# MoE tokens gathered by indirect DMA and expert outputs added to DRAM rows by accumulating DMA

## The chip, the cores and the metric

One core of one Trainium2 chip runs the kernel. The metric is device time in microseconds, the median of several runs. Engines are named as in the profile: PE (TensorE) with its weight loads PEld, DVE (VectorE), ACT (ScalarE), POOL (GpSimd) and SP (SyncE); a q behind a name is that engine's DMA queue.

## What is computed

A trunk of two layers on 256 tokens of 1024 float32 values. Each layer has a token mixer and a channel mixer; the second layer's channel mixer is a mixture of 8 experts of width 3584, two for each token.

```
def swiglu(h, w1, w3, w2):
    return (jax.nn.silu(h @ w1) * (h @ w3)) @ w2

def moe_ffn(h, router, we1, we3, we2):
    logits = (h @ router).astype(jnp.float32)
    top_vals, top_idx = lax.top_k(logits, TOP_K)
    top_w = jax.nn.softmax(top_vals, axis=-1)
    combine = jnp.sum(jax.nn.one_hot(top_idx, N_EXPERTS, dtype=jnp.float32) * top_w[..., None], axis=-2)
    ...
    for e in range(N_EXPERTS):
        out = out + combine[..., e:e + 1] * swiglu(h, we1[e], we3[e], we2[e])
    return out
```

## The kernel before

Every engine has a program of its own, written by hand, and semaphores between them; nothing else sets the order. An engine works through its program in order, so an instruction that waits holds back all behind it.

**Weights.** They come in units of 1 MB, in the order of use. SP loads a unit into one of six raw slots (`load`) once the low half of the unit six before has been made. ACT makes its high half (`hi`, w_hi, line 444), DVE its low half, raw minus high (`lo`, w_lo, line 708). There are three slots for the halves: `hi` of a unit waits until PE has done with the unit three before. PE multiplies in three passes, high by high, high by low and low by high (`product`, lines 1112 to 1114).

**An item** is an expert with up to 128 of its tokens; here there are eight. Its width is worked off in seven chunks of 512. A chunk has six units: two each of w1, w3 (1024 rows to 512 columns) and, a chunk behind, w2 (512 rows to 1024 columns). PE does up_w1, up_w3 with the transposes of the chunk before (`g_transposes`, line 1275) between w3's two units, then `down` for the chunk before. The chunks from 2 on are a loop.

**Tokens.** `routing` on DVE finds each token's two experts, their weights and, counted over tokens, its place in each expert's list; `route` holds place and weight. `select` (line 984) takes the columns of one expert into `cur` and builds `sel`, a 0/1 matrix of tokens by places, by comparing places with a row of numbers (line 995). PE gathers: `gather` (line 1355) multiplies h by `sel`, which gives the chosen rows, transposed, in two PSUM banks; ACT and DVE split them into actT_hi and actT_lo (lines 646, 1001). At the other end PE transposes `sel` (line 1412), ACT copies that to `selT`, and `scatter` (line 1394) multiplies it with the split output y_hi, y_lo; DVE adds the product, times each token's weight, to x (`add_back`, line 1019).

**Order at an item's end** (`body` with `following`): the next item's gather stands on PE ahead of the last `down`, and this item's scatter between the next item's w1 and w3. DVE selects the next item's tokens at the end of chunk 1, ahead of the loop over chunks 2 to 6. POOL does nothing in this part. `for_items` runs this for seven items in a loop, then the last item without a following one, then items that an expert with more than 128 tokens would need.

Of the kernel before, what the change touches and what calls it, by code (L numbers as in the profile page):

```python
# [23 lines left out]
P = 128  # L24
# [21 lines left out]
def trunk(nc, ins, out):  # L46
# [57 lines left out]
    moe_down = ins["l1_moe_w2"].rearrange("e (k p) n -> e p k n", p=P)  # L104

    with ExitStack() as ctx:
        def sb(name, shape, dt=F32):
# [54 lines left out]
        total = sb("total", [TT])  # L162
        route = sb("route", [E, 2 * TT])
        place = sb("place", [TT, E])
# [5 lines left out]
        items = sb("items", [1 + 2 * E], I32)  # L170
        cur = sb("cur", [2 * TT])
        cur_weight = sb("cur_weight", [TT])
# [5 lines left out]
        gT_hi, gT_lo = branch_hi[0], branch_lo[0]  # L178
        y_hi, y_lo = (m[1].rearrange("p c n -> p (c n)") for m in (branch_hi, branch_lo))

        ps = ctx.enter_context(nc.psum_tensor("ps", [P, 8, BANK], F32))
# [64 lines left out]
        items_ready = sem("items_ready")  # L246
        cur_ready = sem("cur_ready")
        sel_ready = sem("sel_ready")
        gather_done = sem("gather_done")
# [19 lines left out]
        RESIDUALS = 3  # L269
        COUNT_BANK = 6  # L270
        scatter_banks = ((2, 3), (5, 7))

        block = ctx.enter_context(nc.Block())

        def moe_unit(kind, i, c, u):


            if kind != "down":
                at = u + (0 if kind == "w1" else 2)
                return Unit(MOE0 + at, i) if isinstance(c, int) and c == 0 else Unit(MOE0 - 2 + at, i, c)  # L280
            if isinstance(c, int) and c == MOE_CHUNKS:
                return Unit(MOE0 + 6 * MOE_CHUNKS - 2 + u, i)
            return Unit(MOE0 + 2 + u, i, c)

        def items_of(eng):
# [76 lines left out]
        def _(eng):  # L362
# [20 lines left out]
            done(eng.iota(iota_e[:, :], [[1, E]], base=0, channel_multiplier=0, allow_small_or_imprecise_dtypes=True))  # L383
            done(eng.iota(iota_s[:, :], [[1, SEQ]], base=0, channel_multiplier=0, allow_small_or_imprecise_dtypes=True))
            eng.memset(mean_of[:, :], 1.0 / C).then_inc(consts_ready, 1)
            eng.memset(ones[:, :], 1.0).then_inc(consts_ready, 1)
# [27 lines left out]
            for l in range(2):  # L414
                if l:
                    lo(Unit(LAYER_UNITS + 1))
                load_gain(eng, 2 * l + 1)

                if l:
                    eng.wait_ge(lnsilu_ready, NC * l)  # L420
                for n in range(ACT_TAPS):
                    c = DVE_TILES + n % (NC - DVE_TILES)
                    acc = conv_a[:, c, :]
                    if n < NC - DVE_TILES:
                        eng.wait_ge(tap_ready, ACT_TAPS * l + n + 1)
                        eng.tensor_scalar(acc, tap(n), params[l][:, BIAS + c:BIAS + c + 1], None,
                                          ALU.add).then_inc(tap_added, 1)
                    else:
                        eng.wait_ge(tap_added, ACT_TAPS * l + n + 1 - (NC - DVE_TILES))
                        eng.wait_ge(tap_ready, ACT_TAPS * l + n + 1)  # L430
                        eng.tensor_tensor(acc, acc, tap(n), ALU.add).then_inc(tap_added, 1)  # L431
                if l == 0:
                    lo(Unit(MIX_UNITS + 1))
                load_gain(eng, 2 * l + 2)


        @block.scalar
        def _(eng):
# [203 lines left out]
            def gathered_hi(i):  # L642

                for b in range(2):
# [3 lines left out]
                                         ACT.Copy).then_inc(hsel_hi_ready, 1)  # L648

            def y_high(i):  # L650

                eng.wait_ge(unit_done, moe_unit("down", i, MOE_CHUNKS, 1).n + 1)
                for b in range(2):
                    nc.scalar.activation(y_hi[:, BANK * b:BANK * (b + 1)], ps[:, b, :],
                                         ACT.Copy).then_inc(y_hi_ready, 1)
# [5 lines left out]
            def body(i, following):  # L661
# [7 lines left out]

                eng.wait_ge(selT_done, i + 1)  # L670
                nc.scalar.activation(selT[:, :], ps[:, 5, 0:SEQ], ACT.Copy).then_inc(selT_ready, 1)
                with eng.Fori(2, MOE_CHUNKS) as c:
# [6 lines left out]
                else:  # L679
# [3 lines left out]
                    for u in range(2):  # L683
                        hi(moe_unit("w1", j, 0, u))
                    y_high(i)
                    up(j, 0, 2)

            n = for_items(eng, start, body, 3)
            for t in range(TT):
                eng.wait_ge(x_ready, n * 4 + (4 * RESIDUALS - 2 * (TT - 1 - t)))  # L690
                norm(4, t)
# [3 lines left out]
        def _(eng):  # L695
# [231 lines left out]
            def routing():  # L927
# [33 lines left out]
                done(v.tensor_scalar(route[:, :, 0:TT].rearrange("p e t -> p t e"), place[:, :, :], -1.0, None, ALU.add))  # L961

            def overflow():

# [18 lines left out]
            def select(i, e, group, read_by=None):  # L983
# [3 lines left out]
                if read_by is not None:  # L987
                    eng.wait_ge(cur_ready, read_by * 2 + 2)
                nc.vector.tensor_copy(cur[:, :].rearrange("p (a n) -> p a n", a=1),
                                      route[:, bass.ds(e, 1), :]).then_inc(cur_ready, 1)  # L990
                eng.wait_ge(cur_ready, i * 2 + 1)
                if read_by is not None:
                    eng.wait_ge(selT_done, read_by + 1)
                for t in range(TT):
                    nc.vector.tensor_scalar(sel[:, t, :], iota_s[:, P * group:P * group + P], cur[:, t:t + 1], None,
                                            ALU.is_equal).then_inc(sel_ready, 1)

            def gathered_lo(i):
# [6 lines left out]
            def y_low(i):  # L1005

                for b in range(2):
                    part = slice(BANK * b, BANK * (b + 1))
                    eng.wait_ge(y_hi_ready, i * 2 + b + 1)
                    nc.vector.tensor_tensor(y_lo[:, part], ps[:, b, :], y_hi[:, part],  # L1010
                                            ALU.subtract).then_inc(y_lo_ready, 1)

            def add_back(i, t):

                eng.wait_ge(cur_ready, i * 2 + 2)
                for b in range(2):
                    eng.wait_ge(scatter_done, i * 4 + 2 * t + b + 1)
                    part = x[:, t, BANK * b:BANK * (b + 1)]
# [10 lines left out]
            def start(i, prepared):  # L1029
# [4 lines left out]
                if isinstance(i, int):  # L1034
                    lo(Unit(MOE0 + 2))
                    overflow()
                first_g(i, up(i, 0, prepared))
# [6 lines left out]
            def body(i, following):  # L1044
# [8 lines left out]

                eng.wait_ge(x_ready, i * 4 + 4 * RESIDUALS)
                nc.vector.tensor_copy(cur_weight[:, :], cur[:, TT:2 * TT]).then_inc(cur_ready, 1)
                if following is not None:
                    select(*following(), read_by=i)
                with eng.Fori(2, MOE_CHUNKS) as c:
                    chunk(c)
# [7 lines left out]
                else:  # L1067
                    j = following()[0]
                    lo(moe_unit("down", i, MOE_CHUNKS, 1))
                    gathered_lo(j)  # L1070
                    up(j, 0, 0, 2)
                    y_low(i)
                    up(j, 0, 2, 3)
                    add_back(i, 0)
                    n = up(j, 0, 3)
                    add_back(i, 1)
                    first_g(j, n)

# [19 lines left out]
            norm_block(3, 5, MOE0)  # L1098
            routing()
            for_items(eng, start, body, 3)  # L1100
            for t in range(TT):
# [4 lines left out]
        def _(eng):  # L1106
# [242 lines left out]
            def gather(i, b):  # L1349
# [7 lines left out]
                last.then_inc(gather_done, 1)  # L1357

            def g_of(i, c):
                return i * MOE_CHUNKS + (c + GDENSE)  # L1360
# [25 lines left out]
            def scatter(i):  # L1386

                eng.wait_ge(selT_ready, i + 1)
                for t in range(TT):
                    for b in range(2):  # L1390
                        if t == 0:
                            eng.wait_ge(y_lo_ready, i * 2 + b + 1)
                        for y in (y_hi, y_lo):
# [4 lines left out]
            def start(i, prepared):  # L1398
                gather(i, 0)
                gather(i, 1)  # L1400
                eng.wait_ge(hsel_lo_ready, i * 2 + 2)
                up_w1(i, 0)
                if isinstance(i, int):
# [3 lines left out]
            def body(i, following):  # L1407
                up_w1(i, 1)
                up_w3(i, 1)
                eng.wait_ge(x_ready, i * 4 + 4 * RESIDUALS)  # L1410
                for t in range(TT):
                    last = nc.tensor.transpose(ps[:, 5, P * t:P * t + P], sel[:, t, :], ident[:, :])
                last.then_inc(selT_done, 1)
                down(i, 1, True)
                with eng.Fori(2, MOE_CHUNKS) as c:
                    up_w1(i, c)
# [6 lines left out]
                else:  # L1423
# [3 lines left out]
                    g_transposes(g_of(i, MOE_CHUNKS - 1), 1, BANK, None)  # L1427
                    gather(j, 0)
                    gather(j, 1)
                    down(i, MOE_CHUNKS, False, True)  # L1430
                    eng.wait_ge(hsel_lo_ready, j * 2 + 2)
                    up_w1(j, 0)
                    scatter(i)
                    up_w3(j, 0)

            eng.wait_ge(pool_step, 2)
# [24 lines left out]
```

## Time and profile before

| | us |
|---|---|
| median of 3 runs | 1603.99 |
| lowest and highest of them | 1601.82, 1604.07 |
| span of the profiled execution | 1601.7 |
| PE busy in it | 1514.8 |
| DVE busy | 1294.4 |
| ACT busy | 1009.2 |
| POOL busy | 155.0 |

The span runs from the first to the last instruction of one execution. A row of the timeline gives start, length, engine, line, operation, operands and how many instructions in a row it merges; in brackets stand the idle time ahead of it and what ended that. The ends of matmuls are modelled, so one row's length is more than the distance to the next.

### The profile page before, as it was taken

To read this page: it belongs to the slowest core of one execution; us is meant where nothing else is said; L and a number is where in the kernel's file an instruction comes from. 1 tells how busy PE (TensorE), PEld (TensorE's weight loads), DVE (VectorE), ACT (ScalarE), POOL (GpSimd) and SP (SyncE) were. 2 spreads that over 40 slices of the span, in tenths; PEclk is the share of its full clock that TensorE was granted. 3 is DMA by queue.
4 is the path that set the end of the run, shared out by engine and by line. 5 is a ranking of instruction groups with operands and counts; after the bars stand their busy time and mean duration, and the time that the engine had idled before them with its cause. 6 is when DMAs were issued, how large, how long until landed. Compare 5 with 4: busy or idle time off the path is not lost.

```text
span 1601.7 us, 19865 instructions
## 1 busy us (share of the span) xinstructions
PE 1514.8 (95%) x6922; PEld 1246.7 (78%) x6922; DVE 1294.4 (81%) x1018; ACT 1009.2 (63%) x830; POOL 155.0 (10%) x158
## 2 busy tenths in 40 slices
PE   7968999999986979999999999999999999999996
PEld 5856778887865768887887887888888888888885
DVE  5799755446599778889889889888888888888886
ACT  4674344434674537777767767767776776776774
POOL 2690100001294000000000000000000000000000
PEclk9988999999997979999999999999999999999999
DMA  9434465564533539999999998999999999999992
GB/s 350 153 105 158 157 198 184 197 195 146 184 132 105 184 105 332 377 347 332 385 349 339 375 368 314 370 378 320 365 371 324 363 369 325 363 377 318 366 377 103
DMA packets 189416, 446.91 MB, mean 279 GB/s; under 512 B 7136, under 2 KB 9232, under 8 KB 189376
## 3 DMA queue, kind: packets, MB, share of 16 engines
q1 hardware_dynamic: 188448, 444.10, 77.9%
q0 software_dynamic: 928, 2.28, 0.4%
q8 instruction: 25, 0.41, 0.1%
q14 instruction: 15, 0.12, 0.0%
HBM read 445.30 MB, written 1.05 MB: 279 GB/s over the span
## 4 chain that ended last, share of the span: by engine, by line
PE 76%; DVE 16%; issue 4%; ACT 3%; DVEq 0%; DMA 0%; SPq 0%; ACTq 0%
PE ps L1112 24%; PE ps L1114 24%; PE ps L1113 24%; DVE w_lo L708 6%; DVE conv_a L793 4%; PE ps L1355 2%; PE ps L1275 2%; ACT w_hi L444 2%; DVE x L1019 1%; DVE h L729 1%; DVE conv_b L822 1%; PE ps L1164 1%; DVE newton L723 0%; DMA gain<-in_l_norm 0%; ACT h L452 0%
## 5 line engine op out<-in xcount | busy, mean ns | idle before, releaser
L708 DVE TENSOR_TENSOR w_lo<-raw,w_hi 128x2048 fp32r<-128x2048 f32 x419 | 961.4, 2305 | 230.2 <-ACT w_hi L444 228.8
L444 ACT ACTIVATE w_hi<-raw 128x2048 fp32r<-128x2048 f32 x421 | 805.4, 1916 | 251.9 <-PE ps L1114 250.2
L1112 PE MATMUL ps<-w_hi,actT_hi 128*128 128x512 f32 (+1 forms) x1440 | 573.3, 398 | 50.4 <-DVE w_lo L708 45.4
L1114 PE MATMUL ps<-w_hi,actT_lo 128*128 128x512 f32 (+1 forms) x1440 | 563.8, 392 | 0.0
L1113 PE MATMUL ps<-w_lo,actT_hi 128*128 128x512 f32 (+1 forms) x1440 | 563.2, 391 | 0.0
L1112 PEld LDWEIGHTS ps<-w_hi,actT_hi 128*128 128x128 f32 x1440 | 274.2, 190 | 116.0 <-DVE w_lo L708 55.3
L1114 PEld LDWEIGHTS ps<-w_hi,actT_lo 128*128 128x128 f32 x1440 | 273.9, 190 | 57.6
L1113 PEld LDWEIGHTS ps<-w_lo,actT_hi 128*128 128x128 f32 x1440 | 274.4, 191 | 53.5
L1112 PE MATMUL ps<-w_hi,branch_hi 128*128 128x512 f32 x600 | 236.0, 393 | 3.6 <-DVE w_lo L708 2.2
L1113 PE MATMUL ps<-w_lo,branch_hi 128*128 128x512 f32 x600 | 233.9, 390 | 0.0
L1114 PE MATMUL ps<-w_hi,branch_lo 128*128 128x512 f32 x600 | 233.8, 390 | 0.0
L1112 PEld LDWEIGHTS ps<-w_hi,branch_hi 128*128 128x128 f32 x600 | 112.6, 188 | 30.9 <-issue 2.5
L1114 PEld LDWEIGHTS ps<-w_hi,branch_lo 128*128 128x128 f32 x600 | 112.6, 188 | 24.1
L1113 PEld LDWEIGHTS ps<-w_lo,branch_hi 128*128 128x128 f32 x600 | 112.8, 188 | 21.3
L431 POOL TENSOR_TENSOR conv_a<-conv_a,h 128x256 f32<-128x256 f32 x120 | 126.2, 1090 | 0.0
L793 DVE SCALAR_TENSOR_TENSOR conv_a<-convin_a,params,conv_a 128x256 f32<-128x256 f32 x120 | 90.8, 822 | 0.0
L588 ACT ACTIVATE branch_hi<-ps 128x512 fp32r<-128x512 f32 (+1 forms) x68 | 39.7, 592 | 79.7 <-PE ps L1275 79.7
L582 ACT ACTIVATE gates<-ps 128x512 f32<-128x512 f32 (+1 forms) x68 | 39.7, 593 | 72.9 <-PE ps L1114 72.9
L498 ACT ACTIVATE h<-convin_a,params 128x256 f32<-128x256 f32 x124 | 58.5, 508 | 29.5 <-POOL conv_a L431 29.5
L902 DVE TENSOR_TENSOR branch_lo<-ps,branch_hi 128x512 fp32r<-128x512 f32 (+1 forms) x68 | 45.5, 676 | 20.0 <-ACT branch_hi L588 20.0
L895 DVE TENSOR_TENSOR a_tok<-ps,gates 128x512 f32<-128x512 f32 (+1 forms) x68 | 45.4, 675 | 3.5 <-PE ps L1114 3.5
L459 ACT ACTIVATE actT_hi<-ps 128x512 fp32r<-128x512 f32 x24 | 13.4, 596 | 48.3 <-PE ps L1164 48.3
(144 smaller groups left out, 529.1 us busy)
## 6 DMA issues: line engine op xcount, KB each, us to landing
raw<-in_l_moe_w SPq DMA_DIRECT2D x336, 1024.0 KB, 7.0
raw<-in_l_w_in SPq DMA_DIRECT2D x36, 1024.0 KB, 5.2
raw<-in_l_ffn_w SPq DMA_DIRECT2D x33, 1024.0 KB, 5.1
raw<-in_l_w_o SPq DMA_DIRECT2D x8, 1024.0 KB, 4.8
raw<-in_l_w_b SPq DMA_DIRECT2D x4, 1024.0 KB, 5.0
raw<-in_l_w_a SPq DMA_DIRECT2D x4, 1024.0 KB, 4.9
gain<-in_l_norm POOLq DMA_DIRECT2D x3, 512.0 KB, 4.8
x<-in_x SPq DMA_DIRECT2D x2, 512.0 KB, 5.8
```

What stands on the lines that cost most here:

```text
L431: eng.tensor_tensor(acc, acc, tap(n), ALU.add).then_inc(tap_added, 1)
L444: nc.scalar.activation(w_hi[u.split][:, :], raw[u.raw][:, :], ACT.Copy).then_inc(unit_hi, 1)
L498: nc.scalar.activation(tap(n), convin_a[:, c, k:k + SEQ], ACT.Copy, scale=params[l][:, k * NC + c:k * NC + c + 1]).then_inc(tap_ready, 1)
L582: nc.scalar.activation(silu[:, t, 0:width], ps[:, 4 + t, 0:width], ACT.Silu).then_inc(silu_ready, 1)
L588: nc.scalar.activation(gT_hi[:, 0:k, P * t:P * t + P], ps[:, 4 + t, 0:width].rearrange("p (k n) -> p k n", k=k), ACT.Copy).then_inc(gT_hi_ ...
L708: nc.vector.tensor_tensor(w_lo[u.split][:, :], raw[u.raw][:, :], w_hi[u.split][:, :], ALU.subtract).then_inc(unit_lo, 1)
L793: ins_ = nc.vector.scalar_tensor_tensor(out=conv_a[:, c, :], in0=src, scalar=w, in1=conv_a[:, c, :], op0=ALU.mult, op1=ALU.add)
L895: nc.vector.tensor_tensor(g_tok[:, t, 0:width], ps[:, 6 + t, 0:width], silu[:, t, 0:width], ALU.mult).then_inc(g_ready, 1)
L902: nc.vector.tensor_tensor(gT_lo[:, 0:k, P * t:P * t + P], ps[:, 4 + t, 0:width].rearrange("p (k n) -> p k n", k=k), gT_hi[:, 0:k, P * t:P ...
L1112: mm(dst, act_hi, wh, start=start, stop=False)
L1113: mm(dst, act_hi, wl, start=False, stop=False)
L1114: return mm(dst, act_lo, wh, start=False, stop=stop)
```

## The change

The items 1 to 7 get their tokens, and the items 0 to 6 give their outputs back, through rows in DRAM. Item 0's tokens are gathered by PE as before, and item 7's outputs scattered by PE as before.

Two DRAM tensors are new: h_rows, a copy of h, and sum_rows, a copy of x; each has 128 spare rows behind the 256. POOL stores them after the mixer. For each item PE multiplies `sel` by two columns for each of the two token tiles (`slots`): the token's number less 256 less its place, and its weight. A place thus gets its token's row number, or a spare row if it is empty, and its weight; DVE puts them in slot_row and slot_weight. POOL then loads the next item's rows by an indirect DMA into hsel_tok (the space of v_tok), and PE only transposes them (`gather_rows`). At an item's end ACT copies the output out of PSUM times slot_weight (`y_weighted`), and POOL adds the rows to sum_rows by an indirect DMA that accumulates. Before the last item's scatter ACT loads x from sum_rows, after all seven have landed.

```diff
@@ tensors
+    h_rows = nc.dram_tensor("h_rows", [SEQ + P, D], F32, kind="Internal").ap()
+    sum_rows = nc.dram_tensor("sum_rows", [SEQ + P, D], F32, kind="Internal").ap()
...
-        route = sb("route", [E, 2 * TT])
+        route = sb("route", [E, 4 * TT])
...
@@ gpsimd
+            eng.wait_ge(x_ready, 4 * RESIDUALS)
+            for t in range(TT):
+                eng.dma_start(sum_rows[P * t:P * t + P, :], x[:, t, :]).then_inc(sum_landed, 16)
...
+            for i in range(E - 1):
+                eng.wait_ge(slots_ready, i + 2)
+                if i:
+                    eng.wait_ge(gather_done, 2 * (i + 1))
+                eng.indirect_dma_start(hsel_tok, None, h_rows[:, :],
+                                       bass.IndirectOffsetOnAxis(ap=slot_row[:, i + 1:i + 2].bitcast(mybir.dt.uint32), axis=0)
+                                       ).then_inc(hsel_landed, 16)
+                eng.wait_ge(y_ready, 2 * (i + 1))
+                eng.wait_ge(sum_landed, 16 * (SUM_STORES + i))
+                eng.indirect_dma_start(sum_rows[:, :], bass.IndirectOffsetOnAxis(ap=slot_row[:, i:i + 1].bitcast(mybir.dt.uint32), axis=0),
+                                       y_tok, None, compute_op=ALU.add).then_inc(sum_landed, 16)
@@ scalar, body
-                eng.wait_ge(selT_done, i + 1)
-                nc.scalar.activation(selT[:, :], ps[:, 5, 0:SEQ], ACT.Copy).then_inc(selT_ready, 1)
+                if following is None:
+                    if isinstance(i, int):
+                        eng.wait_ge(sum_landed, 16 * (SUM_STORES + E - 1))
+                        eng.dma_start(x[:, :, :], sum_rows[0:SEQ, :].rearrange("(t p) d -> p t d", p=P)
+                                      ).then_inc(x_ready, RELOAD)
+                    eng.wait_ge(selT_done, scattered(i) + 1)
+                    nc.scalar.activation(selT[:, :], ps[:, 5, 0:SEQ], ACT.Copy).then_inc(selT_ready, 1)
...
-                    y_high(i)
+                    y_weighted(i)
@@ vector
+            def slots(i):
+
+                eng.wait_ge(slots_done, i + 1)
+                nc.vector.tensor_copy(slot_weight[:, bass.ds(i, 1)], ps[:, SLOT_BANK, 1:2])
+                nc.vector.tensor_tensor(slot_row[:, bass.ds(i, 1)], slot_of[:, :], ps[:, SLOT_BANK, 0:1],
+                                        ALU.add).then_inc(slots_ready, 1)
@@ vector, body
-                eng.wait_ge(x_ready, i * 4 + 4 * RESIDUALS)
-                nc.vector.tensor_copy(cur_weight[:, :], cur[:, TT:2 * TT]).then_inc(cur_ready, 1)
-                if following is not None:
+                if following is None:
+                    eng.wait_ge(x_ready, i * 4 + (RELOADED - 4 * (E - 1)))
+                    nc.vector.tensor_copy(cur_weight[:, :], cur[:, TT:2 * TT]).then_inc(weight_ready, 1)
+                else:
                     select(*following(), read_by=i)
+                    slots(following()[0])
                 with eng.Fori(2, MOE_CHUNKS) as c:
                     chunk(c)
...
-                    up(j, 0, 0, 2)
-                    y_low(i)
-                    up(j, 0, 2, 3)
-                    add_back(i, 0)
-                    n = up(j, 0, 3)
-                    add_back(i, 1)
-                    first_g(j, n)
+                    first_g(j, up(j, 0))
@@ tensor
+            def gather_rows(i):
+
+
+                eng.wait_ge(hsel_landed, i * 16)
+                for b in range(2):
+                    for k in range(4 * b, 4 * b + 4):
+                        last = nc.tensor.transpose(ps[:, 2 + b, P * (k % 4):P * (k % 4) + P],
+                                                   hsel_tok[:, P * k:P * k + P], ident[:, :])
+                    last.then_inc(gather_done, 1)
+
+            def slots(i):
+
+                eng.wait_ge(sel_ready, i * TT + TT)
+                for t in range(TT):
+                    last = mm(ps[:, SLOT_BANK, 0:2], sel[:, t, :], cur[:, 2 * TT + 2 * t:2 * TT + 2 * t + 2],
+                              start=(t == 0), stop=(t == TT - 1))
+                last.then_inc(slots_done, 1)
@@ tensor, start
                 eng.wait_ge(hsel_lo_ready, i * 2 + 2)
+                if isinstance(i, int):
+                    slots(i)
                 up_w1(i, 0)
@@ tensor, body
-                eng.wait_ge(x_ready, i * 4 + 4 * RESIDUALS)
-                for t in range(TT):
-                    last = nc.tensor.transpose(ps[:, 5, P * t:P * t + P], sel[:, t, :], ident[:, :])
-                last.then_inc(selT_done, 1)
+                if following is None:
+                    eng.wait_ge(x_ready, i * 4 + (RELOADED - 4 * (E - 1)))
+                    for t in range(TT):
+                        last = nc.tensor.transpose(ps[:, 5, P * t:P * t + P], sel[:, t, :], ident[:, :])
+                    last.then_inc(selT_done, 1)
                 down(i, 1, True)
+                if following is not None:
+                    slots(following()[0])
...
-                    gather(j, 0)
-                    gather(j, 1)
+                    gather_rows(j)
                     down(i, MOE_CHUNKS, False, True)
                     eng.wait_ge(hsel_lo_ready, j * 2 + 2)
                     up_w1(j, 0)
-                    scatter(i)
                     up_w3(j, 0)
+                    eng.wait_ge(y_ready, i * 2 + 2)
```

Left out are the buffers, the semaphores, two constants from POOL, `slots_of` (two DVE operations at the end of `routing` that write the columns for `slots`) and the counts of semaphores in functions that now run for one item alone.

On DVE in the middle of an item, between the last product of chunk 1 (a_tok) and the low half of the first w1 unit of chunk 2, the order before was:

```order
L989 ISA [waits cur_ready]
L989 COPY cur<-route 128x4
L991 ISA
L995 TENSOR_SCALAR sel<-iota_s,cur 128x128 [waits selT_done,cur_ready]
L995 TENSOR_SCALAR sel<-iota_s,cur 128x128
L1058 UNCONDITIONAL_BRANCH
L1058 ISA
L707 ISA [waits raw_landed5]
L708 TENSOR_TENSOR w_lo<-raw,w_hi 128x2048 [waits unit_hi]
```

And in the changed kernel:

```order
L1063 COPY cur<-route 128x8
L1067 TENSOR_SCALAR sel<-iota_s,cur 128x128 [waits cur_ready]
L1067 TENSOR_SCALAR sel<-iota_s,cur 128x128
L1073 ISA [waits slots_done]
L1073 COPY slot_weight<-ps 128x1
L1074 REGISTER_ALU
L1074 TENSOR_TENSOR slot_row<-slot_of,ps 128x1
L1140 UNCONDITIONAL_BRANCH
L1140 ISA
L772 ISA [waits raw_landed5]
L773 TENSOR_TENSOR w_lo<-raw,w_hi 128x2048 [waits unit_hi]
```

A wait for PE's slots (slots_done) and two operations of one column now stand between the selectors and the low half. On PE that result stands behind the whole of `down(i, 1)` and directly ahead of w1 of chunk 2 in the changed kernel:

```order
L1190 MATMUL ps<-w_lo,branch_hi 128x512
L1191 MATMUL ps<-w_hi,branch_lo 128x512
L1448 ISA
L1450 MATMUL ps<-cur,sel 128x2 [waits sel_ready]
L1450 MATMUL ps<-cur,sel 128x2
L1515 UNCONDITIONAL_BRANCH
L1515 ISA
L1189 MATMUL ps<-w_hi,actT_hi 128x512 [waits unit_lo]
```

Before, the last two of the 24 products of `down` were followed by the branch and w1 at once. On PE at the end of an item, between the last transposes and the last `down`, the order before was:

```order
L1275 MATMUL ps<-ident,a_tok 128x128 [waits g_ready]
L1275 MATMUL ps<-ident,a_tok 128x128 x3
L1352 ISA
L1355 MATMUL ps<-sel,h 128x128 [waits sel_ready]
L1355 MATMUL ps<-sel,h 128x128 x15
L1366 REGISTER_ALU [waits gT_lo_ready]
L1112 MATMUL ps<-w_hi,branch_hi 128x512 [waits unit_lo]
```

And in the changed kernel:

```order
L1352 MATMUL ps<-ident,a_tok 128x128 [waits g_ready]
L1352 MATMUL ps<-ident,a_tok 128x128 x3
L1439 REGISTER_ALU
L1442 MATMUL ps<-ident,v_tok 128x128 [waits hsel_landed]
L1442 MATMUL ps<-ident,v_tok 128x128 x7
L1461 REGISTER_ALU [waits gT_lo_ready]
L1189 MATMUL ps<-w_hi,branch_hi 128x512 [waits unit_lo]
```

Sixteen products with the selector have become eight transposes of gathered rows.

## Rows read from the trace of the kernel before

**Rows 1.** The page's first line.

```profile
span 1601.7 us, 19865 instructions
```

**Rows 2.** By stretch: PE, PEld, DVE, ACT, POOL busy, clock, DMA share, GB/s.

```profile
840.00:980.00 140.00, 139.15 (x641) 114.50 (x640) 123.88 (x80) 100.56 (x70) 0.00 (x0) 1.00 0.98 349
980.00:1120.00 140.00, 139.52 (x646) 115.08 (x646) 123.35 (x81) 100.96 (x70) 0.00 (x0) 1.00 0.98 355
```

**Rows 3.** Timeline, PE, one expert boundary to the second w2.

```profile
956.94 0.60 PE L1275 MATMUL ps<-ident,a_tok 128*128 128x128 f32 x4
957.37 3.74 PE L1355 MATMUL ps<-sel,h 128*128 128x128 f32 x32
960.86 0.48 PE L1112 MATMUL ps<-w_hi,branch_hi 128*128 128x512 f32 x1
...
966.44 0.39 PE L1112 MATMUL ps<-w_hi,actT_hi 128*128 128x512 f32 x1
...
971.89 0.39 PE L1394 MATMUL ps<-branch_hi,selT 128*128 128x512 f32 x1
...
973.75 0.39 PE L1112 MATMUL ps<-w_hi,actT_hi 128*128 128x512 f32 x1
...
979.73 0.50 PE L1112 MATMUL ps<-w_hi,actT_hi 128*128 128x512 f32 x1 [0.38 <-DVE w_lo L708]
...
991.34 0.48 PE L1112 MATMUL ps<-w_hi,branch_hi 128*128 128x512 f32 x1
```

**Rows 4.** Timeline, DVE, the same boundary.

```profile
958.20 0.69 DVE L902 TENSOR_TENSOR branch_lo<-ps,branch_hi 128x512 fp32r<-128x512 f32 x1 [1.74 <-ACT branch_hi L588]
960.00 2.29 DVE L708 TENSOR_TENSOR w_lo<-raw,w_hi 128x2048 fp32r<-128x2048 f32 x1 [1.11 <-ACT w_hi L444]
962.21 1.28 DVE L1001 TENSOR_TENSOR actT_lo<-ps,actT_hi 128x512 fp32r<-128x512 f32 x2
963.58 4.58 DVE L708 TENSOR_TENSOR w_lo<-raw,w_hi 128x2048 fp32r<-128x2048 f32 x2
...
972.55 1.41 DVE L1019 SCALAR_TENSOR_TENSOR x<-ps,cur_weight,x 128x512 f32<-128x512 f32 x2 [0.69 <-PE ps L1394]
```

**Rows 5.** Timeline, ACT, the same boundary.

```profile
958.07 1.90 ACT L444 ACTIVATE w_hi<-raw 128x2048 fp32r<-128x2048 f32 x1
```

**Rows 6.** Timeline, DVE and PE, the same expert's second w1.

```profile
994.86 4.49 DVE L708 TENSOR_TENSOR w_lo<-raw,w_hi 128x2048 fp32r<-128x2048 f32 x2
...
996.71 0.39 PE L1114 MATMUL ps<-w_hi,branch_lo 128*128 128x512 f32 x1
997.20 0.50 PE L1112 MATMUL ps<-w_hi,actT_hi 128*128 128x512 f32 x1
```

**Rows 7.** Timeline, DVE, a small copy out of PSUM in the routing.

```profile
583.70 0.17 DVE L936 COPY logits<-ps 128x8 f32<-128x8 f32 x1 [1.05 <-PE ps L1334]
```

**Rows 8.** PE behind idle gaps in the mixers: timeline, and by stretch.

```profile
457.74 0.50 PE L1112 MATMUL ps<-w_hi,actT_hi 128*128 128x512 f32 x1 [2.28 <-DVE w_lo L708]
473.78 0.50 PE L1112 MATMUL ps<-w_hi,actT_hi 128*128 128x512 f32 x1 [2.31 <-DVE w_lo L708]
...
501.20 0.79 PE L1112 MATMUL ps<-w_hi,actT_hi 128*128 128x512 f32 x1 [12.04 <-DVE w_lo L708]
...
458.70:462.10 3.40, 3.40 (x10) 2.67 (x9) 3.40 (x5) 2.30 (x6) 3.40 (x5) 0.51 0.92 306
473.80:477.20 3.40, 3.40 (x15) 2.82 (x16) 3.40 (x5) 1.85 (x5) 3.40 (x5) 1.00 0.60 204
...
501.20:506.50 5.30, 5.30 (x13) 4.13 (x14) 5.30 (x11) 0.00 (x0) 0.00 (x0) 0.50 0.62 198
```

**Rows 9.** Transfers: loads of 1 MB, who waited, POOL's 512 KB, rate by slice.

```profile
DMA to landing us min/median/max: 4.7/6.8/16.9
...
  ACT w_hi L444: 1.7, 1
...
gain<-in_l_norm POOLq DMA_DIRECT2D x3, 512.0 KB, 4.8
...
GB/s 350 153 105 158 157 198 184 197 195 146 184 132 105 184 105 332 377 347 332 385 349 339 375 368 314 370 378 320 365 371 324 363 369 325 363 377 318 366 377 103
```

More of the change, by code:

```diff
@@ L162, in trunk @@
         total = sb("total", [TT])
-        route = sb("route", [E, 2 * TT])
+        route = sb("route", [E, 4 * TT])
+        token_of = sb("token_of", [TT])
+        slot_of = sb("slot_of", [1])
+        slot_row = sb("slot_row", [E], I32)
+        slot_weight = sb("slot_weight", [E])
         place = sb("place", [TT, E])
@@ L170, in trunk @@
         items = sb("items", [1 + 2 * E], I32)
-        cur = sb("cur", [2 * TT])
+        cur = sb("cur", [4 * TT])
         cur_weight = sb("cur_weight", [TT])
@@ L179, in trunk @@
         y_hi, y_lo = (m[1].rearrange("p c n -> p (c n)") for m in (branch_hi, branch_lo))
+        hsel_tok = v_tok.rearrange("p t n -> p (t n)")
+        y_tok = b_tok.rearrange("p t n -> p (t n)")
         ps = ctx.enter_context(nc.psum_tensor("ps", [P, 8, BANK], F32))
@@ L247, in trunk @@
         cur_ready = sem("cur_ready")
+        weight_ready = sem("weight_ready")
+        slots_done = sem("slots_done")
+        slots_ready = sem("slots_ready")
+        h_stored = sem("h_stored")
+        sum_landed = sem("sum_landed")
+        hsel_landed = sem("hsel_landed")
+        y_ready = sem("y_ready")
         sel_ready = sem("sel_ready")
@@ L270, in trunk @@
         COUNT_BANK = 6
+        SLOT_BANK = 7
+        SUM_STORES = TT + 1
+        RELOAD = 32
+        RELOADED = 4 * RESIDUALS + RELOAD
         scatter_banks = ((2, 3), (5, 7))
@@ L283, in moe_unit, with scattered @@
             return Unit(MOE0 + 2 + u, i, c)
+        def scattered(i):
+            return i - (E - 1)
         def items_of(eng):
@@ L384, in _ @@
             done(eng.iota(iota_s[:, :], [[1, SEQ]], base=0, channel_multiplier=0, allow_small_or_imprecise_dtypes=True))
+            done(eng.iota(token_of[:, :], [[P, TT]], base=-SEQ, channel_multiplier=1, allow_small_or_imprecise_dtypes=True))
+            done(eng.iota(slot_of[:, :], [[1, 1]], base=SEQ, channel_multiplier=1, allow_small_or_imprecise_dtypes=True))
             eng.memset(mean_of[:, :], 1.0 / C).then_inc(consts_ready, 1)
@@ L434, in _ @@
                 load_gain(eng, 2 * l + 2)
+            eng.wait_ge(x_ready, 4 * RESIDUALS)
+            for t in range(TT):
+                eng.dma_start(sum_rows[P * t:P * t + P, :], x[:, t, :]).then_inc(sum_landed, 16)
+            eng.dma_start(sum_rows[SEQ:SEQ + P, :], x[:, 0, :]).then_inc(sum_landed, 16)
+            for t in range(TT):
+                eng.wait_ge(h_ready, 3 * TT + t + 1)
+                eng.dma_start(h_rows[P * t:P * t + P, :], h[:, t, :]).then_inc(h_stored, 16)
+            eng.dma_start(h_rows[SEQ:SEQ + P, :], h[:, 0, :]).then_inc(h_stored, 16)
+            eng.wait_ge(h_stored, 16 * (TT + 1))
+            for i in range(E - 1):
[9 more added lines that the diff above has]
+                                       y_tok, None, compute_op=ALU.add).then_inc(sum_landed, 16)
         @block.scalar
@@ L648, in gathered_hi, with y_weighted @@
                                          ACT.Copy).then_inc(hsel_hi_ready, 1)
+            def y_weighted(i):
+                eng.wait_ge(unit_done, moe_unit("down", i, MOE_CHUNKS, 1).n + 1)
+                eng.wait_ge(sum_landed, 16 * SUM_STORES + i * 16)
+                eng.wait_ge(slots_ready, i + 1)
+                for b in range(2):
+                    nc.scalar.activation(y_tok[:, BANK * b:BANK * (b + 1)], ps[:, b, :], ACT.Copy,
+                                         scale=slot_weight[:, bass.ds(i, 1)]).then_inc(y_ready, 1)
             def y_high(i):
@@ L689, in _ @@
             for t in range(TT):
-                eng.wait_ge(x_ready, n * 4 + (4 * RESIDUALS - 2 * (TT - 1 - t)))
+                eng.wait_ge(x_ready, n * 4 + (RELOADED - 4 * (E - 1) - 2 * (TT - 1 - t)))
                 norm(4, t)
@@ L961, in routing, with slots_of @@
                 done(v.tensor_scalar(route[:, :, 0:TT].rearrange("p e t -> p t e"), place[:, :, :], -1.0, None, ALU.add))
+            def slots_of():
+                v = nc.vector
+                parts = route[:, :, 2 * TT:4 * TT].rearrange("p e (t a) -> p e t a", a=2)
+                done(v.tensor_tensor(parts[:, :, :, 0], token_of[:, :].rearrange("p (a t) -> p a t", a=1).to_broadcast([P, E, TT]),
+                                     route[:, :, 0:TT], ALU.subtract))
+                done(v.tensor_copy(parts[:, :, :, 1], route[:, :, TT:2 * TT]))
             def overflow():
@@ L987, in select @@
                 if read_by is not None:
-                    eng.wait_ge(cur_ready, read_by * 2 + 2)
+                    eng.wait_ge(slots_done, read_by + 1)
                 nc.vector.tensor_copy(cur[:, :].rearrange("p (a n) -> p a n", a=1),
                                       route[:, bass.ds(e, 1), :]).then_inc(cur_ready, 1)
-                eng.wait_ge(cur_ready, i * 2 + 1)
-                if read_by is not None:
-                    eng.wait_ge(selT_done, read_by + 1)
+                eng.wait_ge(cur_ready, i + 1)
                 for t in range(TT):
@@ L1008, in y_low @@
                     part = slice(BANK * b, BANK * (b + 1))
-                    eng.wait_ge(y_hi_ready, i * 2 + b + 1)
+                    eng.wait_ge(y_hi_ready, scattered(i) * 2 + b + 1)
                     nc.vector.tensor_tensor(y_lo[:, part], ps[:, b, :], y_hi[:, part],
@@ L1013, in add_back @@
             def add_back(i, t):
-                eng.wait_ge(cur_ready, i * 2 + 2)
+                eng.wait_ge(weight_ready, scattered(i) + 1)
                 for b in range(2):
-                    eng.wait_ge(scatter_done, i * 4 + 2 * t + b + 1)
+                    eng.wait_ge(scatter_done, scattered(i) * 4 + 2 * t + b + 1)
                     part = x[:, t, BANK * b:BANK * (b + 1)]
@@ L1099, in _ @@
             routing()
+            slots_of()
             for_items(eng, start, body, 3)
@@ L1357, in gather @@
                 last.then_inc(gather_done, 1)
+            def gather_rows(i):
+                eng.wait_ge(hsel_landed, i * 16)
+                for b in range(2):
+                    for k in range(4 * b, 4 * b + 4):
[8 more added lines that the diff above has]
+                last.then_inc(slots_done, 1)
             def g_of(i, c):
@@ L1386, in scatter @@
             def scatter(i):
-                eng.wait_ge(selT_ready, i + 1)
+                eng.wait_ge(selT_ready, scattered(i) + 1)
                 for t in range(TT):
@@ L1391, in scatter @@
                         if t == 0:
-                            eng.wait_ge(y_lo_ready, i * 2 + b + 1)
+                            eng.wait_ge(y_lo_ready, scattered(i) * 2 + b + 1)
                         for y in (y_hi, y_lo):
@@ L1401, in start @@
                 eng.wait_ge(hsel_lo_ready, i * 2 + 2)
+                if isinstance(i, int):
+                    slots(i)
                 up_w1(i, 0)
@@ L1409, in body @@
                 up_w3(i, 1)
-                eng.wait_ge(x_ready, i * 4 + 4 * RESIDUALS)
-                for t in range(TT):
-                    last = nc.tensor.transpose(ps[:, 5, P * t:P * t + P], sel[:, t, :], ident[:, :])
-                last.then_inc(selT_done, 1)
+                if following is None:
+                    eng.wait_ge(x_ready, i * 4 + (RELOADED - 4 * (E - 1)))
+                    for t in range(TT):
+                        last = nc.tensor.transpose(ps[:, 5, P * t:P * t + P], sel[:, t, :], ident[:, :])
+                    last.then_inc(selT_done, 1)
                 down(i, 1, True)
+                if following is not None:
+                    slots(following()[0])
                 with eng.Fori(2, MOE_CHUNKS) as c:
```

## Prediction

> **What bounds the kernel now.** I read the page's totals first, then busy time by stretch, then the timeline of one expert on TensorE, VectorE and ScalarE, then the DMA views. The expert stage runs from about 590 to 1590 us. In it TensorE is busy 139.15 to 139.52 of 140 us at full clock, VectorE some 124, and the DMA share stands at 0.98 [rows 2]. So TensorE sets the pace, with VectorE close behind and the transfers close behind that. I write w1a, w1b, w3a, w3b and w2a, w2b for the two halves (units of 1 MB, 12 matmuls each here) of an expert's three weights in a chunk. A unit goes raw, then ScalarE's high half, then VectorE's low half, then TensorE; there are three slots for the halves, so VectorE is never more than two or three units ahead. Matmuls follow each other every 0.227 us (960.86 to 966.44 is 24 of them and one restart gap of 0.09 [rows 3]), 2.73 us for a unit, against 2.29 us for a low half [rows 4].
>
> One expert boundary shows where TensorE waits for VectorE. The chain there is: transposes of the last product at 956.94, ScalarE's next high half at 958.07 [rows 5], VectorE's low half of the last w2b 960.00 to 962.29, the low halves of the gathered rows at 962.21 (1.28 us), the next expert's w1a low half 963.58 to 965.87 [rows 4]. TensorE begins that w1a at 966.44 [rows 3]: only 0.5 us later than this chain allows.
>
> **The change, part by part, on that boundary.** Times go on from the row at 956.94.
>
> The gather on TensorE goes: 32 records from 957.37 to 960.86, 3.49 us [rows 3]. In its place stand 8 transposes; four took 956.94 to 957.37, so 8 take 0.87 and end at 958.24. But the 2.6 us are not gained. w2a needs the low half of the last product, ready at 958.89 [rows 4]; it ends 961.8; w2b waits for its low half until 962.29, ends 965.08; w1a waits until 965.87. TensorE starts w1a at 965.93 in place of 966.44: **0.5 us gained**, the rest is the chain above, which the change doesn't touch.
>
> The scatter's 8 matmuls go, 971.89 to 973.75: 1.86 us. With them go VectorE's four adds to x (two pairs of 1.41 us [rows 4]) and two subtractions. These made VectorE late for the w1a of the second chunk, where TensorE's start-to-start time is 0.77 and not 0.23 [rows 3]: another 0.54 us. Without them VectorE's low halves run on from 963.58, each behind its high half; by my count the one that was late is ready at 976.4, and TensorE wants it at 976.8. The two selector transposes and their restart gap go too, 0.2. So w2(1), which now starts at 991.34, starts at about 988.3: **3.1 us gained** in all, and its last matmul moves from 996.71 [rows 6] to 993.6.
>
> The addition that costs stands right behind it. After w2(1) TensorE computes the slots (two small matmuls, four records at 3.49/32 = 0.11 us: 0.44 us). VectorE, in its queue, waits for that result, does two operations of one column, and only then splits w1a and w1b of the next chunk. Before, it went from the selectors straight to w1a's low half, 994.86 to about 997.1, and TensorE began at 997.20, already waiting for it [rows 6]. There is no spare time to hide the new wait. Now: slots begin 993.8, the last record begins 994.15 and is out about 0.26 later, 994.4; two operations at 0.17 [rows 7] and their handovers end at 994.85; the low half ends at 997.14; TensorE begins at 997.2. The stall is 2.8 us idle, and w1a begins when it does now. **Gain and stall cancel: 0.0 us an expert, seven times.** Bounds: small operations at half or double their price change the stall by -0.4 to +0.6 us; a boundary that gains only the scatter's 1.86 us leaves +1.2. That is -3 to +8 us in all; I take 0, as each term has its row.
>
> What doesn't cancel is the clock. Six idle gaps of TensorE of 2.26 to 2.31 us stand in the mixers (one is at 457.74). Behind four of them (from 83.3, 107.2, 458.7, 482.6) the granted clock is 0.50 for about 3.4 us, behind two it stays at 1.00 [rows 8]. At 0.50 a matmul takes 0.43 us and not 0.227, so 3.4 us lose 1.6. A gap of 2.8 us should be no kinder: I take five of seven, at 1.5 each since some of the slow stretch falls into the gap: **+7.5 us** (0 to 11). No row before has such a gap within the expert stage.
>
> The last expert gets x back. ScalarE waits for all scatters and issues a load of 1 MB only after the first chunk's high halves, about when TensorE ends w3(1) (988 on this scale). TensorE waits for it ahead of the selector transposes and w2(1), VectorE ahead of its next low halves, ScalarE ahead of selT. Loads of 1 MB land 4.7 us after their issue at best, 6.8 in the median [rows 9]. I take 7.0, less the 0.26 us by which TensorE now waits at 997.20: **+6.7 us** (4.4 to 9). Behind a gap of 12.04 us the clock was 0.50 for 5.3 us [rows 8]; here that costs 5.3 x 0.47 = **+2.5** (0 to 3).
>
> At the first expert two VectorE operations lie ahead of the selectors and two matmuls ahead of w1: 0.4 + 0.5, about **+1.0** (0 to 2). Cut to nothing: the stores of x and h rows, about 3 MB on POOL's queue during the routing, when all raw slots are full; each gather, issued a hundred microseconds ahead; each scatter, whose rows nobody reads before the last expert. If that cover were gone, one transfer of 512 KB cost 4.8 us from POOL [rows 9].
>
> Sum: 0 + 7.5 + 6.7 + 2.5 + 1.0 = 17.7 us on a span of 1601.7 [rows 1], so 1619.4. The median of the runs, 1603.99, is 2.3 above that span (the lowest, 1601.82, is 0.1 above): 1621.7, in round numbers **1622**.
>
> **Rivals.** *The clock holds* at seven gaps of 2.8 us, as it did twice in six: without the 7.5 us, 1614.
>
> *The transfers become the bound.* An expert moves 42 units, 44.0 MB, in 124 us at 355 GB/s. The change adds 0.52 MB for a gather and 0.52 for a scatter, 1.05 if adding reads its target. If a share of 0.98 means that 2% are left, an expert needs 121.5 us for the weights and 3.0 to 4.4 for this: 0.5 to 1.9 us over, 3 to 13 in seven; with 8, 1630. Against it: a slice of the page moved 385 GB/s [rows 9], at which 45.6 MB take 118 us; and in the whole run high halves waited for loads 1.7 us, once [rows 9]. The Trainium skill (DMA: Bandwidth & Descriptors, Specifications) puts a core's share of HBM at about 358 GB/s; by that an expert would need 126 to 127 us, an estimate, and the sum would grow by 14 to 24 us. The trace's 385 GB/s is above it, and I go by the trace.
>
> *A late scatter.* y is ready at about 966.4 and ScalarE wants the last sum at 988.1: 21.7 us for rows added in DRAM, which no row prices. Twice POOL's 4.8 us is 9.6 and fits; the longest load took 16.9 us [rows 9]. If adding takes 30 us, TensorE waits 8 us more: 1630.
>
> *Faster:* the slots' wait is covered. If VectorE came out of it 2.3 us before TensorE ends w2(1), the 3.1 us would stay seven times: -21.7, no slow clock behind it, and +10.2 from the rest: 1592. For it: the removed matmuls are TensorE's own, and it is busy 139.5 of 140 us [rows 2]. Against: the wait is on a matmul queued behind w2(1) itself, and the low half is queued behind the wait.
>
> **How the numbers follow.** Forecast 0.60 (1622, from 1612 to 1633 by its bounds); clock holds 0.15 (1614); transfers 0.10 (1630); late scatter 0.07 (1630); covered wait 0.08 (1592). 1609 to 1636 leaves out the faster case, the lowest of the second and the highest of the third and fourth, together about 0.18. About 0.2%, 3 us, is what a measurement of this kernel can tell from no change. Faster takes the last case, 0.07 of its 0.08. Within 0.2% I put 0.07: the clock holds and the reload lands at its best. Slower: 0.86.
>
> **What would show it.** Right: in each of seven experts TensorE idle 2.5 to 3.1 us between the slots' matmuls and w1 of the second chunk, released by VectorE; w2(1) about 3 us nearer to the last product's transposes; 0.50 clock behind most of these gaps; one gap of 5 to 9 us in the last expert, released by a DMA. Wrong: w1a of an expert's first chunk well before 965.9 on this scale (the chain isn't the limit); high halves that wait for loads; a gap in the last expert much over 9 us; gaps at slots under 1 us.

## The result and the profile after

The changed kernel takes 1622.37 us in the median (1621.78 to 1622.45), the kernel before 1603.22 in the runs beside it: a ratio of 1.0123, 95% interval 1.0109 to 1.0137. It is slower by 19 us, and the forecast was 1622. The profiled spans are 1620.5 and 1601.7 us, 18.8 apart.

From the page:

```profile
PE 1500.6 (93%) x6716; PEld 1228.5 (76%) x6716; DVE 1269.2 (78%) x987; ACT 1007.3 (62%) x823; POOL 182.2 (11%) x180
```

PE is busy 14 us less and DVE 25 us less, and the span is longer all the same. So the totals don't tell; where the engines wait does. By stretch, against [rows 2] (PE, PEld, DVE, ACT, POOL busy, clock, DMA share, GB/s):

```profile
840.00:980.00 140.00, 134.79 (x598) 109.63 (x599) 117.39 (x71) 101.05 (x71) 5.29 (x3) 0.99 0.98 351
980.00:1120.00 140.00, 135.63 (x609) 111.13 (x609) 117.36 (x70) 99.83 (x68) 3.16 (x2) 0.99 1.00 359
```

PE, busy all but 0.5 to 0.9 us of 140 before, now idles 4.4 to 5.2. The expert boundary that [rows 3] show stands 7.36 us later here. PE first:

```profile
964.30 0.60 PE L1352 MATMUL ps<-ident,a_tok 128*128 128x128 f32 x4
964.73 1.04 PE L1442 MATMUL ps<-ident,v_tok 128*128 128x128 f32 x8
966.39 0.49 PE L1189 MATMUL ps<-w_hi,branch_hi 128*128 128x512 f32 x1 [0.62 <-DVE branch_lo L967]
969.71 0.50 PE L1189 MATMUL ps<-w_hi,branch_hi 128*128 128x512 f32 x1 [0.30 <-DVE w_lo L773]
973.11 0.50 PE L1189 MATMUL ps<-w_hi,actT_hi 128*128 128x512 f32 x1 [0.34 <-DVE w_lo L773]
992.30 0.60 PE L1352 MATMUL ps<-ident,a_tok 128*128 128x128 f32 x4
...
1000.69 0.40 PE L1191 MATMUL ps<-w_hi,branch_lo 128*128 128x512 f32 x1
1000.92 0.51 PE L1450 MATMUL ps<-cur,sel 128*128 128x2 f32 x4
1004.48 0.50 PE L1189 MATMUL ps<-w_hi,actT_hi 128*128 128x512 f32 x1 [3.05 <-DVE w_lo L773]
```

The gather's place is now 1.04 us long, and three short waits stand behind it, one for each link of the chain through ACT and DVE. At the end stands the wait that the forecast was about: 3.05 us for DVE. DVE in the same place:

```profile
998.38 0.48 DVE L1067 TENSOR_SCALAR sel<-iota_s,cur 128x128 f32<-128x128 f32 x2
1001.57 0.16 DVE L1073 COPY slot_weight<-ps 128x1 f32 x1 [2.71 <-PE ps L1450]
1001.68 0.15 DVE L1074 TENSOR_TENSOR slot_row<-slot_of,ps 128x1 f32 x1
1002.08 4.55 DVE L773 TENSOR_TENSOR w_lo<-raw,w_hi 128x2048 fp32r<-128x2048 f32 x2 [0.25 <-issue]
```

DVE has the selectors at 998.9 and then waits 2.71 us for two matmuls of 0.11 us a record, which PE does only behind w2(1). Then the low half runs, and PE waits for that. Each engine waits for the other in turn.

Behind the gap (by stretch, columns as above; a clock of 1.00 is 2.4 GHz, 0.50 is 1.2 GHz):

```profile
1005.00:1008.40 3.40, 3.40 (x9) 2.67 (x9) 3.40 (x2) 0.00 (x0) 0.00 (x0) 0.50 0.85 294
...
627.70:631.10 3.40, 3.40 (x15) 2.84 (x16) 3.40 (x2) 0.38 (x1) 0.85 (x1) 1.00 0.64 186
1505.90:1510.20 4.30, 4.27 (x11) 3.47 (x12) 1.50 (x2) 2.18 (x2) 0.00 (x0) 0.51 1.03 409
```

Six of the seven gaps (3.02 to 3.06 us) are followed by 3.4 us at a clock of 0.50; the first, at 627.7, is not. And the last expert's reload, on PE and on ACT with its DMA queue (ACTq):

```profile
1505.93 0.69 PE L1510 MATMUL ps<-ident,sel 128*128 128x128 f32 x2 [5.82 <-DMA x<-sum_rows]
...
1497.50 0.66 ACTq L733 DMA_DIRECT2D x<-sum_rows  x1
1497.90 1.91 ACT L495 ACTIVATE w_hi<-raw 128x2048 fp32r<-128x2048 f32 x1
```

Put side by side by the start of the last product's transposes in each chunk, the two timelines give the account (the middle of an expert runs from the transposes in its first chunk to those in its second, a boundary from those of its last product to those in the next expert's first chunk):

| part | us |
|---|---|
| up to the first expert's first chunk | +0.8 |
| middle of expert 0 (gap, clock stays at 1.00) | +3.0 |
| middle of experts 1 to 6 (gap, then half clock), 4.6 to 4.7 each | +27.9 |
| seven boundaries, -3.0 to -3.1 each | -21.6 |
| middle of the last expert (reload, then half clock) | +8.0 |
| small drift over the loops | +0.7 |
| sum | +18.8 |

The first row is not clear of chance variation. The eight runs whose programs agree up to there (this one, e1 to e6 and e8) reach those transposes at 612.4 to 615.8 us, the kernel before at 614.7.

### The profile page after: what moved, and what is told of

Same layout as the page of the kernel before. It is cut to its first block, busy times and chain, and to the rows that moved or that the text cites. A ratio compares the mean times of both kernels' runs of the same rounds, so it can differ in the third digit from the quotient of the medians.

```text
span 1620.5 us, 19424 instructions
## 1 busy us (share of the span) xinstructions
PE 1500.6 (93%) x6716; PEld 1228.5 (76%) x6716; DVE 1269.2 (78%) x987; ACT 1007.3 (62%) x823; POOL 182.2 (11%) x180
## 4 chain that ended last, share of the span: by engine, by line
PE 78%; DVE 15%; issue 3%; ACT 3%; DMA 1%; DVEq 0%; ACTq 0%; SPq 0%
PE ps L1189 25%; PE ps L1191 25%; PE ps L1190 25%; DVE w_lo L773 6%; DVE conv_a L858 4%; PE ps L1352 2%; ACT w_hi L495 2%; DVE h L794 1%; DVE actT_lo L1080 1%; DVE conv_b L887 1%; PE ps L1241 1%; DMA x<-sum_rows 1%; DVE newton L788 0%; DMA gain<-in_l_norm 0%; ACT h L503 0%
## 5 line engine op out<-in xcount | busy, mean ns | idle before, releaser
L459 POOL TENSOR_TENSOR conv_a<-conv_a,h 128x256 f32<-128x256 f32 x120 | 126.2, 1089 | 0.0
L484 POOL DMA_INDIRECT sum_rows<-b_tok,slot_row x7 | 15.1, 2156 | 679.0 <-ACT b_tok L707 679.0
```

## The experiments

Theory: a boundary gains 3.1 us and the gap takes it back; what is left is the low clock behind the gaps, the reload, and the start. The rivals are these: the transfers are the bound; PE's own work is the limit, so that what the gather saves counts in full; the low clock costs nothing.

**The slots taken a chunk later** (e1). VectorE's wait goes behind chunk 2, which is written out ahead of the loop for it; nothing else moves.

```diff
                     select(*following(), read_by=i)
+                    chunk(2)
                     slots(following()[0])
-                with eng.Fori(2, MOE_CHUNKS) as c:
+                with eng.Fori(2 if following is None else 3, MOE_CHUNKS) as c:
                     chunk(c)
```

> The changed kernel, but VectorE takes the slots' result (its wait and two operations) one chunk later, behind chunk 2, so that the low halves of the second w1 no longer queue behind it. Theory (the wait in VectorE's queue makes seven gaps of 3.05 us, and the low clock behind six of them costs 1.6 us each): the gaps shrink to about 0.4 us, the clock stays at 1.00 in the expert stage until the reload; 7 x 2.65 + 6 x 1.6 = 28 us less, about 1594, faster than the kernel before. Rival, transfers are the bound: an expert cannot take less than 124.5 to 126 us, so at most 0 to 10 us less, 1612 to 1622, and high halves wait for loads.

Measured: 1590.0 us, ratio to before 0.9924 (0.9907 to 0.9941). The order of two lines on one engine is worth 32 us and turns the change from a loss into a gain. All seven gaps are gone, and no low clock stands in the stage until the reload, at 1470. It is 4 us better than expected. In the spans it is 5 us better, and 2.4 us of that lie ahead of the experts, where the two programs do the same; the rest is that PE goes from the slots straight into w1, without the 0.4 us I had left it.

**The reload waited for at the end** (e2). PE and DVE drop their waits on x in the last expert's first chunk; the final adds wait instead. The lines at the top change alike on both engines.

```diff
                 if following is None:
-                    eng.wait_ge(x_ready, i * 4 + (RELOADED - 4 * (E - 1)))
+                    if not isinstance(i, int):
+                        eng.wait_ge(x_ready, i * 4 + (RELOADED - 4 * (E - 1)))
...
                 eng.wait_ge(weight_ready, scattered(i) + 1)
+                if isinstance(i, int):
+                    eng.wait_ge(x_ready, RELOADED)
```

> The changed kernel, but in the last expert x loaded from the summed rows is waited for only by the adds at the very end, not ahead of the selector transposes and the second chunk. Theory (the reload costs 5.8 us of idle TensorE and about 2 us of low clock behind it): 8 us less, about 1614.5; the seven gaps at the slots and their low clock stay. Rival, ScalarE's wait for the last scatter is what holds: no more than 1 us less, 1621 to 1623.

Measured: 1613.41 us, 1.0066 (1.0049 to 1.0082), 9 us under the changed kernel. The account has 8.0 for the reload, and e3 against e1 gives 7.8.

**Both** (e3).

> Both of the two preceding edits together. Theory: the two costs are independent, 28 + 8 = 36 us less than the changed kernel, about 1586, 1% faster than the kernel before; what is left against it is the start's 0.8 us. Rival, transfers are the bound: not below 1604.

Measured: 1582.25 us, 0.9868 (0.9852 to 0.9885): 40 us under the changed kernel, 1.3% faster than the one before. The two costs, 32 and 9, add up to within 1.3 us. Its middle by stretch:

```profile
840.00:980.00 140.00, 138.70 (x629) 113.82 (x629) 121.03 (x72) 104.02 (x70) 7.11 (x3) 1.00 1.01 369
980.00:1120.00 140.00, 138.71 (x633) 113.87 (x632) 121.76 (x75) 102.84 (x70) 4.96 (x2) 1.00 1.02 374
```

PE idles 1.3 us in 140, which is the three links of the boundary's chain. The transfers run at 369 to 374 GB/s; they had room.

**The gap filled** (e4). The wait stays; PE gets 12 matmuls to do in it, whose result nobody reads.

```diff
                     slots(following()[0])
+                    for _ in range(12):
+                        mm(ps[:, 5, :], gT_hi[:, 0, 0:P], y_hi[:, 0:BANK], start=True, stop=True)
```

> The changed kernel with 12 matmuls of 512 columns (into a bank nobody reads) behind the slots' matmuls, in the gap in which TensorE waits for VectorE: 12 x 0.227 = 2.7 us of work in 3.05 us of idle. The wait itself stays. Theory (six of the seven gaps are followed by 3.4 us at half clock that cost 1.6 us each): the clock stays at 1.00 there, 9.6 us less, about 1612.5. Rival, the low clock costs nothing because VectorE or the transfers set the pace behind the gap: 1620 to 1624.

Measured: 1611.42 us, 1.006 (1.0042 to 1.0078), 11 us under the changed kernel, with 84 matmuls more. PE in the gap:

```profile
997.00 0.51 PE L1450 MATMUL ps<-cur,sel 128*128 128x2 f32 x4
997.37 2.98 PE L1516 MATMUL ps<-branch_hi 128*128 128x512 f32 x12
1000.57 0.50 PE L1189 MATMUL ps<-w_hi,actT_hi 128*128 128x512 f32 x1 [0.21 <-DVE w_lo L773]
```

From the slots to w1 are 3.57 us, against 3.56 in the changed kernel: the wait is as long as it was. The clock stays at 1.00 from 597.6 to the reload. So the low clock has a price of its own, and it is TensorE's pace that counts behind the gap. Filling a wait with idle work is no cure, but it separates the wait from what follows it.

**The gather back on TensorE** (e5), in e3. POOL's gather goes with it, which the lines below leave out.

```diff
-                    gather_rows(j)
+                    gather(j, 0)
+                    gather(j, 1)
```

> The kernel of e3 (both waits moved later), but TensorE gathers by the selector matmul as before the change; only the scatter goes by DMA. Theory (at the boundary the chain from the last product's transposes through ScalarE and VectorE to the next w1a is the limit, so of the 2.6 us by which the gather is shorter only about 0.7 count): 7 x 0.7 = 5 us over e3, about 1587. Rival (TensorE's own work is the limit, all 2.6 us count): 18 us over, about 1600.

Measured: 1588.78 us, 0.9915 (0.9898 to 0.9931), 6.5 us over e3, 0.9 an expert. The gather by DMA saves PE about 2.6 us of matmuls an expert; a third of that is gained.

**The gather alone** (e7): the kernel before, with slots (taken a chunk later), an indirect DMA and transposes for the gather; the scatter as before.

> The kernel before the change, with the gather alone by DMA (slots, slot rows taken one chunk later, indirect DMA, transposes); the scatter stays on TensorE and VectorE, and nothing is added to DRAM rows. Theory: 0.7 us gained at each boundary, 0.2 to 0.4 lost to the slots' matmuls, 0.8 at the start: within 4 us of the kernel before. Rival (TensorE's own work is the limit): 2.6 - 0.4 us an expert, 15 us faster.

Measured: 1600.94 us, 0.9989 (0.998 to 0.9999): 1 us or 0.1% faster, less than a measurement tells from no change. With e5 this places the gain. Of the 20 us by which e3 beats the kernel before, e5 (the scatter alone) has 13, and the gather 1 to 6.5, by which of the two it is added to. By itself it must also pay for the slots, which the scatter needs in any case.

**Four gathers for one** (e6) and **ten** (e8), in e3. POOL gathers the same rows again, one transfer after the other.

```diff
-                eng.indirect_dma_start(hsel_tok, None, h_rows[:, :],
+                for r in range(4):
+                    if r:
+                        eng.wait_ge(hsel_landed, 16 * (4 * i + r))
+                    eng.indirect_dma_start(hsel_tok, None, h_rows[:, :],
...
-                eng.wait_ge(hsel_landed, i * 16)
+                eng.wait_ge(hsel_landed, i * 64)
```

> The kernel of e3, but POOL gathers each expert's rows four times, one after the other: 1.57 MB more for each of seven experts, the result the same. Theory (the transfers have reserve): no change, 1580 to 1584. Rival (the DMA share of 0.98 is a full queue): 1.57 MB at 0.36 MB per us, 4.4 us an expert, 31 us in all, about 1613, and high halves wait for loads.

> The kernel of e3 with ten gathers for each expert in place of one: 4.7 MB more, 11% of an expert's weights. Theory: an expert takes 121.3 us there; 45.1 + 4.7 = 49.8 MB at the fastest slice's 380 MB per ms are 131 us, so here the transfers must become the bound: up to 10 us an expert, 40 to 70 us slower than e3, and high halves wait for loads. If it costs nothing, the reserve is larger than the fastest slice shows. Rival (the queue is full already): 13 us an expert, 92 us.

Measured: e6 1579.78 us, 0.986 (0.9844 to 0.9877), no slower than e3; e8 1687.63, 1.0544 (1.0526 to 1.0561), 105 us over e3. By stretch, e6:

```profile
840.00:980.00 140.00, 138.69 (x631) 113.87 (x630) 120.91 (x72) 103.72 (x71) 12.14 (x6) 1.00 1.04 381
980.00:1120.00 140.00, 138.71 (x632) 113.94 (x631) 121.87 (x75) 103.27 (x70) 10.35 (x5) 1.00 1.04 385
```

At 381 to 385 GB/s PE is as busy as in e3 and the clock stays up: 1.57 MB more an expert cost nothing. A DMA share of 0.98 before was no full queue. The Trainium skill (DMA: Bandwidth & Descriptors, Specifications) puts a core's share of HBM at about 358 GB/s; this stretch runs above it, and the measurement decides.

e8 doesn't answer what it was made for. Who waited for whom there, engine and line, us in total, times, longest:

```profile
PE ps L1449 <- DMA v_tok<-h_rows,slot_row: 77.9, 6, 13.0
...
ACT w_hi L498 <- DMA raw<-in_l_moe_w: 37.2, 43, 2.0
...
PE ps L1196 <- DVE w_lo L776: 2.5, 8, 0.4
```

At every boundary (six of the seven lie between 640 and 1540 us, which these lines cover) PE waits 13 us for the last of the ten gathers, each of which lands a median of 8.5 us after its issue: ten in a row don't fit between the slots and the boundary. An expert takes 15 us more than in e3, and 13 of them are this wait; behind one of the waits the clock stands at 0.50 for another 5.8 us (992.6 to 998.4), which accounts for about the rest. High halves do wait for loads, 37 us in 43 short waits, but what of that reaches PE through the low halves is 2.5 us. So the 105 us, over the 40 to 70 expected, are the row of gathers and the clock behind it. Whether full transfers also make each gather slower, 8.5 us against 4.9 for one by itself, this run can't tell.

## Why the prediction was right, and where its terms were off

**The boundary.** "3.1 us gained in all" was counted to the last matmul of w2(1). The table cuts earlier, at the transposes ahead of it, and has 3.0 to 3.1 at all seven. The row of before for the boundary shown:

```profile
988.03 0.60 PE L1275 MATMUL ps<-ident,a_tok 128*128 128x128 f32 x4
```

That is 31.09 us behind 956.94, against 28.00 in the changed kernel (964.30 to 992.30). Counted as forecast it is 3.4, as the selector transposes give another 0.3: the last matmul moves from 996.71 to 993.33 on the scale of before. The parts stand in the rows. From the transposes to w1a are 8.81 us, against 9.50 before: 0.7 gained, where I had 0.5. The rest comes with the scatter and DVE's adds. (The working's 0.227 us a matmul is 0.229 by the two rows that it names; over a unit that is 0.02 us.) e5 and e7 say the same from outside: with the gather back 6.5 us are lost, not the 18 that PE's own work would make, and the gather alone gains 1, not 15.

**The gap.** I had 2.8 us idle and found 3.05. The missing part is the 0.25 us "issue" ahead of DVE's low half, at the entry of its loop, which I hadn't priced; the kernel before enters its loop there too and shows no such idle time (994.86, [rows 6]), so its cause stays open. Gain and stall cancel within 0.1 us an expert, as the middle of expert 0 (+3.0) and a boundary (-3.1) show: w1a begins at 997.12 on the scale of before, against 997.20.

**The clock** was the uncertain term: 7.5 us, five falls of seven. It was six, at 1.6 us: 9.8 from the timelines (27.9 less six times the 3.0 of expert 0), 11 from e4. Which gap is spared is not fixed: in e2, with the same seven gaps, it is the fourth. That expert takes 124.5 us from its first product's transposes to the next expert's, and five of the others 126.0 to 126.2. So the count of falls is in part chance, as far as these runs show; the price of one, 1.6 us, comes out the same in both ways of reading it.

**The reload.** I had 7.0 us from issue to landing, with the issue when PE ends w3(1). It was issued at 1497.50, 2.4 us ahead of that: the row of the DMA stands 0.4 us ahead of the start of the high half (1497.90) that precedes it in ACT's program. And it took 8.4 us to land, by when PE and DVE were released, not 7.0. The two errors cancel in part: 5.8 us idle against my 7.0. With the low clock behind it the last expert loses 8.0, against 9.2 forecast.

**The start**: 0.8 for 1.0, which the spread of the runs there doesn't let one call confirmed. **Late scatter**: the sums landed 11.0 us after their issue in the median, 11.3 at most, over the 9.6 that I had called twice POOL's transfer. It was in time in the last expert too: there the reload was issued 18.5 us after the scatter (1479.00 to 1497.50). **Covered wait**: that rival's price, 1592, is what e1 measured when the wait was covered, 1590; the program as given doesn't cover it. **Transfers**: e6 rules them out as the bound.

So the path held: the boundary, the stall that takes its gain back, the clock and the reload stand where they were forecast. The sizes held less well: the clock was 2.3 us or more over its term, the reload 1.2 under. That the sum, 17.7 for 18.8, is closer than the clock's term is in part luck.

## What to carry to other kernels

A new wait costs what is queued behind it on its engine, not what it waits for: two operations of 0.15 us cost seven gaps of 3 us because the split of the next weights stood behind them, and one chunk later these gaps were gone. Work taken off the busiest engine is gained only until the next link becomes the limit, so follow the chain before counting. And where the pace is TensorE's, price an idle gap with the slow clock behind it.

## What the runs showed that I had not expected

From the list of DMA issues in the changed kernel, with the median time to landing at the end:

```profile
v_tok<-h_rows,slot_row POOLq DMA_INDIRECT x7, 4.9
sum_rows<-b_tok,slot_row POOLq DMA_INDIRECT x7, 11.0
```

An accumulating scatter of 128 rows thus took 11.0 us from issue to landing, and 2.2 us of POOL's time to issue; a gather of as many rows 4.9 and 1.0. The one DMA from ACT was issued ahead of an instruction that precedes it in ACT's program. And 84 matmuls whose results nobody reads made a kernel 11 us faster.
